# Down products: first slices split into other tiles, banks read in another order, and the second layer norm's high part made in one operation

### What does this kernel compute?

```python
# second block
h1 = _layer_norm(ALPHA * h + mix, ln1_g[i], ln1_b[i])
hid = jax.nn.silu(jnp.einsum("bsd,df->bsf", h1, w_ffn_gate[i])) * jnp.einsum("bsd,df->bsf", h1, w_ffn_up[i])
ffn = jnp.einsum("bsf,fd->bsd", hid, w_ffn_down[i])            # D_FF = 2816
ple = (jax.nn.sigmoid(jnp.einsum("bsd,de->bse", h1, w_ple_gate[i]) + b_ple_gate[i])
       * jnp.einsum("bsr,rd->bsd", p[i], w_ple[i]))
h = _layer_norm(ALPHA * h1 + ffn + ple, ln2_g[i], ln2_b[i])
...
# third block
h = rms_norm(x, pre_norm2[l]) * (1.0 + sc2) + sh2
f = jnp.square(jax.nn.relu(h @ w_ff1[l])) @ w_ff2[l]           # D_FF_3 = 4096
x = x + g2 * rms_norm(f, post_norm2[l])
```

### What was edited?

The first slice of each down product gets tiles of its own for the right side's parts, outside `h`; the other slot's right side goes to `h`. The first slices follow the last slices of the product before in the rule on the two sets, and their splits are called among that product's last tiles. At the middle of each down product the four banks are read before the following slice is split (by DVE in block two, by ACT in block three), and the additions or squares that went with the reading come after that slice. In block two the reading of the last `ada` bank and the small work on `ada` and `lam` move behind the first slices. The layer norm `ln1` writes the rounded high part directly from the scaled tile with the shift; the low part adds the shift in its own operation, and ACT adds the shift to the tile itself later, in eight operations beside the products of `pg2`.

```diff
+        for i in range(2):
+            down_slices[i].before = ffn_slices[len(ffn_slices) - 2 + i]
...
-        deep_rhs_high = lambda slot: h[:, 2 * slot:2 * slot + 2, :].rearrange("p a n -> p (a n)")
-        deep_rhs_low = lambda slot: h[:, 4 + 2 * slot:6 + 2 * slot, :].rearrange("p a n -> p (a n)")
+        down_rhs_high = lambda slot: two(32) if slot == down_first else in_h(0)
+        down_rhs_low = lambda slot: two(34) if slot == down_first else in_h(2)
...
 def ffn2_act(act):
             act.activation(W(22 + j), b[:], ACT.Sigmoid, bias=col("b_ple_gate_2", j)).then_inc(sem("tile_read"), 1)
+            act.wait_ge(*seen("x1_split", j + 1))
+            act.activation(X(j), X(j), ACT.Identity, bias=col("ln1_b_2", j)).then_inc(sem("x1_shifted"), 1)
...
-                ada_act(act, L[f"ada3{2 * n + 1}"][0], first=True)
-            act.wait_ge(*seen("lam_sums", 1))
-            act.activation(lam_sum, lam_sum, ACT.Exp).then_inc(signal("lam_exp"), 1)
-            act.wait_ge(sem("tile_read"), up_tiles[-1] + 1)
+                if i != FFN[-1]:
+                    ada_act(act, L[f"ada3{2 * n + 1}"][0], first=True)
             for j, s in enumerate(down_slices):
-                split_high(act, s, ffn_high, two(2 * (j % DEEP2)), deep_rhs_high)
+                if j == 1:
+                    act.wait_ge(sem("tile_ready"), up_tiles[-1] + 1)
+                if j == DEEP2 - 1:
+                    act.wait_ge(sem("tile_read"), up_tiles[-1] + 1)
+                split_high(act, s, ffn_high, two(2 * (j % DEEP2)), down_rhs_high)
+                if j == 1:
+                    ada_act(act, L["ada311"][0], first=True)
+                if j == 3:
+                    act.wait_ge(*seen("lam_sums", 1))
+                    act.activation(lam_sum, lam_sum, ACT.Exp).then_inc(signal("lam_exp"), 1)
...
 def ffn2_dve(dve):
+                late = i == FFN[-1]
+                ada_sum(dve, up_g, small[:, 86:94], step, range(KD if late else 4))
                 for j, tile in enumerate(tiles_of(*L[f"fu{i}"])):
+                    if late and j == 1:
+                        split_low(dve, down_slices[0], ffn_high, two(0), down_rhs_high, down_rhs_low)
                     b = read_tile(dve, tile, j == 0)
                     dve.tensor_tensor(W(at), W(at), b[:], ALU.mult).then_inc(sem("tile_read"), 1)
...
             for j, s in enumerate(down_slices):
-                split_low(dve, s, ffn_high, two(2 * (j % DEEP2)), deep_rhs_high, deep_rhs_low)
+                if j:
+                    split_low(dve, s, ffn_high, two(2 * (j % DEEP2)), down_rhs_high, down_rhs_low)
+                if j == 3:
+                    ada_dve(...)
+                    lam_dve(dve)
+                if j == DEEP2:
+                    for k in range(4):
+                        down_read(dve, k)
                 if j == DEEP2 + 1:
-                    down_out(dve, 0)
-            down_out(dve, 1)
+                    for k in range(4):
+                        down_add(dve, k)
+            for k in range(4, KD):
+                down_read(dve, k)
+                down_add(dve, k)
...
 block2_act, block2_dve: ln1
-            norm_act(act, "ln1", X, TMP, ln1_rstd, ln_eps, shift=lambda k: col("ln1_b_2", k), dst=X, also=x1_high)
+            norm_act(act, "ln1", X, TMP, ln1_rstd, ln_eps, shift=lambda k: col("ln1_b_2", k), dst=X, high=Hn)
...
-                dve.wait_ge(sem("x1_high"), k + 1)
-                dve.tensor_tensor(parts(x_low(k)), X(k), parts(Hn(k)), ALU.subtract).then_inc(signal("x1_split"), 1)
+                dve.wait_ge(*norm_at("ln1", "out", k + 1))
+                dve.scalar_tensor_tensor(parts(x_low(k)), X(k), col("ln1_b_2", k), parts(Hn(k)), ALU.add,
+                                         ALU.subtract).then_inc(signal("x1_split"), 1)
...
 third block
+        for i in range(2):
+            ff2_slices[i].before = ff1_slices[len(ff1_slices) - 2 + i]
+        deep_rhs_high = lambda slot: two(44) if slot == ff2_first else in_h(0)
+        deep_rhs_low = lambda slot: two(46) if slot == ff2_first else in_h(2)
...
 def out3_act(act):
             for j, tile in enumerate(tiles_of(*L["ff1"])):
                 if j + 2 < len(ff1_slices):
                     split_high(act, ff1_slices[j + 2], ff1_high)
+                else:
+                    ff2_high(j - D_FF3 // P + 2)
                 act.wait_ge(sem("tile_read"), tile + 1)
                 act.activation(W(j), W(j), ACT.Square).then_inc(signal("ff1_squared"), 1)
-            act.wait_ge(*seen("ff1_squared", D_FF3 // P))
-            for j, s in enumerate(ff2_slices):
-                if j < 2:
-                    act.wait_ge(sem("tile_ready"), L["ff1"][-1].first_tile + 3 + j)
-                split_high(act, s, ff1_high, ff2_rhs(j), deep_rhs_high)
+            for j in range(2, len(ff2_slices)):
+                ff2_high(j)
+                if j == DEEP3:
+                    ff2_out(act, 0)
                 if j == DEEP3 + 1:
-                    ff2_out(act, 0)
+                    ff2_squares(act)
```

More of the change, by code:

```diff
@@ L2752, in build @@
         DEEP2 = len(down_slices) // 2
+        for i in range(2):
+            down_slices[i].before = ffn_slices[len(ffn_slices) - 2 + i]
+        assert ffn_slices[-2].q % 2 == down_slices[0].q % 2
         ffn_high = lambda slot: two((30, 46)[slot])
@@ L2755, in build @@
         ln1_rstd = W(28)
-        deep_rhs_high = lambda slot: h[:, 2 * slot:2 * slot + 2, :].rearrange("p a n -> p (a n)")
-        deep_rhs_low = lambda slot: h[:, 4 + 2 * slot:6 + 2 * slot, :].rearrange("p a n -> p (a n)")
+        in_h = lambda i: h[:, i:i + 2, :].rearrange("p a n -> p (a n)")
+        down_first = down_slices[0].q % 2
+        down_rhs_high = lambda slot: two(32) if slot == down_first else in_h(0)
+        down_rhs_low = lambda slot: two(34) if slot == down_first else in_h(2)
         def ffn2_pe(pe):
-            project_begin(pe, pg_slices[:2], ffn_high, Hn, x_low, lambda k: (sem("x1_high"), k + 1),
+            project_begin(pe, pg_slices[:2], ffn_high, Hn, x_low, lambda k: norm_at("ln1", "out", k + 1),
                           lambda k: pe.wait_ge(*seen("x1_split", k + 1)))
@@ L2780, in means @@
                     norm_mean(pe, k, X)
-            project_deep_split(pe, down_slices[:DEEP2 + 6], ffn_high, deep_rhs_high, deep_rhs_low)
+            project_deep_split(pe, down_slices[:DEEP2 + 6], ffn_high, down_rhs_high, down_rhs_low)
             means(range(4))
-            project_deep_split(pe, down_slices[DEEP2 + 6:], ffn_high, deep_rhs_high, deep_rhs_low, False)
+            project_deep_split(pe, down_slices[DEEP2 + 6:], ffn_high, down_rhs_high, down_rhs_low, False)
             means(range(4, KD))
@@ L2808, in ffn2_act, with down_read, down_add @@
                         q += 1
-                ada_act(act, L[f"ada3{2 * n + 1}"][0], first=True)
-            act.wait_ge(*seen("lam_sums", 1))
-            act.activation(lam_sum, lam_sum, ACT.Exp).then_inc(signal("lam_exp"), 1)
-            act.wait_ge(sem("tile_read"), up_tiles[-1] + 1)
+                if i != FFN[-1]:
+                    ada_act(act, L[f"ada3{2 * n + 1}"][0], first=True)
             for j, s in enumerate(down_slices):
-                split_high(act, s, ffn_high, two(2 * (j % DEEP2)), deep_rhs_high)
[L2817 to L2823, removed]
+                if j == 1:
[8 more added lines that the diff above has]
+                    act.activation(lam_sum, lam_sum, ACT.Exp).then_inc(signal("lam_exp"), 1)
+        def down_read(dve, j):
+            b = read_tile(dve, L["down2"][2 if j < 4 else 5].first_tile + j % 4, j == 0)
+            if j == 0:
+                dve.wait_ge(sem("x1_shifted"), KD)
+            dve.scalar_tensor_tensor(X(j), X(j), ALPHA, b[:], ALU.mult, ALU.add).then_inc(sem("tile_read"), 1)
+        def down_add(dve, j):
+            dve.wait_ge(sem("tile_read"), L["down2"][2 if j < 4 else 5].first_tile + j % 4 + 1)
+            dve.tensor_tensor(X(j), X(j), W(22 + j), ALU.add).then_inc(signal("x_ffn2"), 1)
         def ffn2_dve(dve):
@@ L2841, in ffn2_dve @@
                         ada_sum(dve, gate_g, small[:, 86:94], step, range(4, KD))
-                ada_sum(dve, up_g, small[:, 86:94], step, range(4))
+                late = i == FFN[-1]
+                ada_sum(dve, up_g, small[:, 86:94], step, range(KD if late else 4))
                 for j, tile in enumerate(tiles_of(*L[f"fu{i}"])):
+                    if late and j == 1:
+                        split_low(dve, down_slices[0], ffn_high, two(0), down_rhs_high, down_rhs_low)
                     b = read_tile(dve, tile, j == 0)
@@ L2849, in ffn2_dve @@
                         q += 1
-                    if j == 0:
+                    if j == 0 and not late:
                         ada_sum(dve, up_g, small[:, 86:94], step, range(4, KD))
-            ada_dve(dve, L["ada311"][0], 0, 48, col("b_ada_3", 0, 48),
-                    ((0, col("pre_norm1_3", 0, 8)), (1, col("pre_norm2_3", 0, 8))), "ada3_ready")
```

(47 more changed lines are left out.)

### What did one profiled run look like?

One profiled execution on the slowest core, in us unless ns is written; L12 is line 12 of the kernel. 1 busy time (PEld: TensorE's weight loads), 2 busy tenths in 40 slices (PEclk: granted clock), 3 DMA queues, 4 the chain that ended last, 5 costly groups with the idle time before them and its releaser, 6 DMA issues.

```text
span 3281.4 us, 36778 instructions
## 1 busy us (share of the span) xinstructions
PE 2929.4 (89%) x15000; PEld 2069.6 (63%) x15000; DVE 1645.9 (50%) x2674; ACT 1039.9 (32%) x1629; POOL 21.1 (1%) x40
## 2 busy tenths in 40 slices
PE   6997886998898799998997999998999978799998
PEld 3875753343443378785565788775877745568776
DVE  6575754222232344328443355545699868343343
ACT  3336232101100242443423222234222266432333
POOL 0000000000000000000000000000000000000000
PEclk8998987999999999998998999998999989999999
DMA  8431004999999812320221255511222200222220
GB/s 293 152 115 53 3 3 189 389 428 427 427 428 428 330 54 75 103 77 6 98 91 57 81 201 184 195 50 46 77 84 85 95 26 26 75 105 103 77 77 26
DMA packets 140189, 479.13 MB, mean 146 GB/s; under 512 B 7440, under 2 KB 11152, under 8 KB 125968
## 3 DMA queue, kind: packets, MB, share of 16 engines
q1 hardware_dynamic: 131696, 459.55, 36.6%
q10 hardware_dynamic: 5760, 8.14, 0.7%
q0 software_dynamic: 2592, 9.44, 0.7%
HBM read 472.92 MB, written 4.19 MB: 145 GB/s over the span
## 4 chain that ended last, share of the span: by engine, by line
PE 66%; DVE 13%; DMA 12%; ACT 5%; issue 2%; SPq 1%; ACTq 0%; DVEq 0%; POOLq 0%; POOL 0%
PE bank L463 16%; PE bank L464 15%; PE bank L465 15%; DMA ring<-in_expert_w 9%; PE bank L1927 5%; PE bank L2480 3%; PE bank L584 2%; DVE A L3091 2%; DMA A<-in_expert_w 2%; DVE ring_parts L459 1%; PE bank L1372 1%; DVE ring L740 1%; DMA ring<-in_w_ada 1%; PE bank L578 1%; PE bank L3009 1%
## 5 line engine op out<-in xcount | busy, mean ns | idle before, releaser
L463 PE MATMUL bank<-h_parts,A_parts 128*128 128x512 f32 x936 | 371.1, 396 | 23.0 <-DVE ring_parts L459 12.9
L459 DVE TENSOR_TENSOR ring_parts<-ring,A_parts 128x1024 fp32r<-128x1024 f32 x198 | 241.6, 1223 | 273.5 <-ACT A_parts L452 273.3
L452 ACT ACTIVATE A_parts<-ring 128x1024 fp32r<-128x1024 f32 x198 | 208.1, 1054 | 513.6 <-PE bank L465 474.2
L464 PE MATMUL bank<-h_parts,A_parts 128*128 128x512 f32 x896 | 352.8, 394 | 0.0
L465 PE MATMUL bank<-h_parts,ring_parts 128*128 128x512 f32 x880 | 346.7, 394 | 0.0
L465 PE MATMUL bank<-A_parts,ring_parts 128*128 128x512 f32 x808 | 317.1, 392 | 0.0
L1927 PE MATMUL bank<-ring,A 128*64 128x512 f32 x864 | 266.4, 625 | 36.8 <-DMA ring<-in_expert_w 25.2
L463 PEld LDWEIGHTS bank<-h_parts,A_parts 128*128 128x128 f32 x936 | 178.0, 190 | 63.6 <-DVE ring_parts L459 19.4
L463 PE MATMUL bank<-A_parts 128*128 128x512 f32 x528 | 211.7, 401 | 4.0 <-DVE ring_parts L459 3.8
L1927 PEld LDWEIGHTS bank<-ring,A 128*64 128x64 f32 x864 | 88.9, 143 | 199.8 <-issue 198.2
L464 PE MATMUL bank<-ring_parts 128*128 128x512 f32 x528 | 207.4, 393 | 0.0
(11 more groups left out here) (557 smaller groups left out, 5157.3 us busy)
## 6 DMA issues: line engine op xcount, KB each, us to landing
ring<-in_expert_w SPq DMA_DIRECT2D x72, 2048.0 KB, 17.6
ring<-in_w_in SPq DMA_DIRECT2D x37, 2048.0 KB, 8.3
A<-in_expert_w SPq DMA_DIRECT2D x36, 2048.0 KB, 21.3
ring<-in_w_ada SPq DMA_DIRECT2D x24, 2048.0 KB, 12.4
ring<-in_w_ff SPq DMA_DIRECT2D x16, 2048.0 KB, 7.9
ring<-in_w_ffn_gate SPq DMA_DIRECT2D x5, 2048.0 KB, 7.8
ring<-in_w_ffn_up SPq DMA_DIRECT2D x5, 2048.0 KB, 7.8
ring<-in_w_o SPq DMA_DIRECT2D x4, 2048.0 KB, 7.8
```

Source lines behind the costliest of these rows:

```text
L452: act.activation(parts(s.shaped(high(s.q % 2))), s.raw(), ACT.Copy).then_inc(sem("split_high"), 1)
L459: eng.tensor_tensor(parts(s.raw()), s.raw(), parts(s.shaped(high(s.q % 2))), ALU.subtract)\
L463: pe.matmul(out, parts(w_high), parts(r_low), start=start, stop=False)
L464: pe.matmul(out, parts(w_high), parts(r_high), start=False, stop=False)
```

### How fast was the old version?

| what | value |
|---|---|
| time, median of 3 runs | 3286.51 us |
| lowest of the 3 runs | 3284.85 us |
| the profiled execution's own time | 3283.34 us |
| its span in the trace | 3281.4 us |
| PE busy | 2929.4 us (89%) |
| DVE busy | 1645.9 us (50%) |
| ACT busy | 1039.9 us (32%) |
| chain that ended last: PE, DVE, DMA, ACT | 66%, 13%, 12%, 5% |

### What was predicted before the run?

TensorE was taken as the bound, and at five seams the ScalarE to VectorE chain that feeds it. 9.3 us (norm) and 29 us (gaps) made 38 us, less 2 us left for what remains: 3250 us, range 3242 to 3264.

### Faster or slower?

Change in run time: -1.2%.

The changed kernel takes 3243.27 us, the median of four runs, against 3285.68 us for the kernel before: 42.4 us less. One of the kernel before's four executions took 5653.07 us; it counts in that median, but not in the ratio, which is taken over the fast runs alone. The ratio is 0.9879 with a 95% interval from 0.9867 to 0.9891, which makes the gain about 36 to 44 us. The profiled execution has a span of 3241.5 us against 3281.4 us, 39.9 us less; what follows goes by these two traces.

The account below looks back on a forecast made before the run.

Parts of the forecast that it names:

- The four gaps of TensorE: At the start and middle of both down products: 20.1 us idle and 9 us of slow matmuls go, 29 us.
- the slow matmuls: After each gap some ten to thirteen matmuls take 0.43 us in place of 0.23, 9 us more in all.
- The norm: ln1, first scaling to third tile's products: one ScalarE step fewer per tile brings 29.3 us to pre2's 20.0, gaining 9.3.
- The 2 us left over for late weights and little slack: Off the 38 us: first down weights issued at 2100.25 must be split by 2113; ff2's slice 17 has little slack.
- The way to a slower kernel: At the seams, early splits hold ScalarE and VectorE ahead of bank reads; eight shifts add 5.8 us: about 3292 us.

Follow-up runs that it names:

- the first filling: The kernel before with 14, 11, 13 and 5 extra matmuls of constants put into TensorE's four gaps, no wait taken away: 3294.09 us, ratio 1.0027.

### Why was the prediction right?

The forecast was 3250 us (3242 to 3264), and 3243.27 us came out. The main cause of the gain is that TensorE no longer waits at four places around the two down products: 20.1 us of waiting are gone, and with them about 9 us that its matmuls lost at a lower clock behind the pauses (0.51 to 0.67 of the full clock in the 5 to 6 us behind each). The rest that can be tied to the change is a shorter loop in the second block's layer norm ln1, 8.1 us. Here ff2 is the second product of the third block, ln2 the norm behind block two's down product, and pre2 the norm ahead of the third block's last two products.

- *The four gaps of TensorE, forecast as 20.1 us of idle time and 9 us of slow matmuls, 29 us in all.* Right, mechanism and size. In the traces the stretch with the down product is 17.0 us shorter and that with ff2 12.5 us, 29.5 us together, and PE's waits there are gone. With only the bank reads put back behind the next split, the kernel took 3256.39 us, and with only the first slices split late again 3259.84 us, 13.1 and 16.6 us more than the 3243.27 us. Each brought back just its own two gaps: 5.2 and 2.7 us at the middles of the two products, where TensorE waits for banks to be read, and 4.4 and 5.7 us at their starts, where it waits for the split. The gap at the start of the first down product had been 6.4 us; the missing 2.0 us fit the small work on the `ada` and `lam` tiles, through which the chain of the kernel before ran for 1.9 us there and which the change moves too. So the early split and the moved work each had a share in that gap. The forecast put ten to thirteen slow matmuls behind each gap; the trace before has that many in the down product, but only eight and seven in ff2. The 9 us hold all the same: PE's busy time fell by 5.5 and 3.5 us in the two products.
- *That the slow matmuls are a consequence of the gaps.* Right. Matmuls of constants put into the gaps of the kernel before, with no wait taken away, made it 8.9 us faster (3277.01 against 3285.96 us). Right behind the first gap the granted clock was then 1.00 in place of 0.51, the upper of its two levels (2.4 GHz) in place of near the lower (1.2 GHz), with the same work on VectorE beside it. The Trainium skill ("TensorE: Matmul & The Clock Gate", section "What's actually happening") says that activity lets the full clock through and idling takes it back to half; by that rule filling the gaps restores the clock, and the trace agrees with its 1.00 against 0.51.
- *The norm, forecast as 9.3 us by likening ln1 to pre2, which took 20.0 us for the same steps.* The mechanism was right and the size 1.2 us too large: the stretch went from 29.3 to 21.2 us, 8.1 us. The loop did become as short as pre2's (10.4 us from the first scaling to the chain's products in both), but behind it nine of ln1's products in the chain took 0.43 us, where pre2 in the kernel before had three before they came down to 0.23. That number is not fixed: in the execution with only the bank reads put back, the same loop was followed by five, and the stretch took 20.4 us. So most of the 1.2 us is the clock behind the norm, on which the forecast said nothing. With ln1 alone put back the stretch took 29.3 us again and the kernel 3254.30 us.
- *The 2 us left over for late weights and little slack.* They weren't needed. In the trace after, the first down weights were issued at 2092.9 us and were there at 2100.9, and the split was ready 0.3 us before TensorE came to it. The worry was close to the mark, as the slack shows.
- *The way to a slower kernel, early splits that hold up the bank reads, and shifts that come on the path.* It didn't happen: no wait of PE is left in the two down products, and the stretch with the eight shifts is as long with them as without (425.35 and 425.32 us).

The difference of the medians, 42.4 us, is larger than the 37.6 us (8.1 + 17.0 + 12.5) that the touched stretches show, but the interval of the ratio, about 36 to 44 us, holds both. Of the two traces, whose spans differ by 39.9 us, the one after is also 2.6 us shorter between ln2 and the end of attention, which the change leaves alone. That stretch took 602.3 us before and 599.7 after, but 602.2 with ln1 alone put back, and 604.2 and 599.9 in the two runs that only fill the gaps of the kernel before. So it varies without the change, and what makes it vary is open. That the time came out near the lower end of the range is this drift and the 2 us that weren't needed, and so in part chance.

Undone one by one, the three parts cost 11.0 + 13.1 + 16.6 = 40.7 us in whole times. Such drift is in these figures too (2.5 us of it in the first), so that they come near 42.4 us proves little. By the touched stretches they cost 8.1 + 10.4 + 15.0 = 33.5 us. With the 2.0 us of the moved small work, and about 1.6 us for the slow products that didn't come back behind the gap of 2.7 us (an estimate: 16 products in place of 23 in the same 5.2 us, at 0.23 us each), that makes 37.1 of the 37.6 us.

### What carries over to other kernels?

Where one product follows another on TensorE, look at the seam: give the first slice of the next one tiles that the last one doesn't read, so that it can be split early (tiles and order were changed and put back together here), and on an engine that runs in order read the finished banks before starting work for the next slice that waits for the end of this one. Price a gap as its wait plus the slow matmuls behind it: in this kernel 20 us of waiting cost 29. Filling a gap with idle matmuls bought back only the second part here, and lost once they outlasted the gap (8.9 us faster with 20 of them, 8.5 us slower with 43).

### What did the runs show of the hardware that was not expected?

- A matmul of 128x512 on plain float32 tiles shows as two in the trace, 0.43 us apart at the full clock, 0.85 us in all; the products of the rounded type take 0.23 us. That is what made the first filling too long.
- A gap of 2.7 us was followed by a granted clock of 0.67 in the kernel before and of 1.00 with the bank reads put back late. In the first case the first four products after it still came 0.23 to 0.31 us apart, before they slowed to 0.43. The second lengthened its stretch by 2.8 us; the first cost about 1.6 us more (an estimate, from 16 products in place of 23 in 5.2 us at 0.23 us each). These are single executions of two kernels, and no run shows what decides it.
